# Score products of the prompt attention sent in pairs, turns and outputs of an older unit between them

**Profiler page.** The page is one execution under the profiler, slowest core; times in us unless marked ns, Lnnn a source line. Parts: engine busy times, 40 slices in busy tenths (PEclk is TensorE's granted clock), DMA queues, the critical chain, the costliest instruction groups (busy, mean ns, idle before and its releaser), DMA issues. The chain is left out here.

```text
span 3028.2 us, 45891 instructions
## 1 busy us (share of the span) xinstructions
PE 2946.4 (97%) x17416; PEld 2479.2 (82%) x17416; DVE 1585.8 (52%) x2678; ACT 1268.2 (42%) x2236; POOL 135.2 (4%) x171
## 2 busy tenths in 40 slices
PE   8999999999989999999999999999999999988998
PEld 7888888889977888788888888879999999855786
DVE  3356455564542111443443433368888888644654
ACT  4444344342221001353433433257777777633322
POOL 0000000000000000000000000100000000021321
PEclk9999999999999999999999999999999999999999
DMA  7433443343434231455555555763444444399442
GB/s 256 154 127 104 153 143 118 122 148 126 142 119 167 83 111 62 163 183 201 193 170 191 166 172 173 205 146 84 107 105 111 101 108 108 127 418 409 157 178 104
DMA packets 271991, 470.59 MB, mean 155 GB/s; under 512 B 23785, under 2 KB 124377, under 8 KB 265529
## 3 DMA queue, kind: packets, MB, share of 16 engines
q1 hardware_dynamic: 269761, 468.00, 47.7%
q0 software_dynamic: 2048, 0.14, 0.0%
HBM read 357.45 MB, written 111.34 MB: 155 GB/s over the span
## 5 line engine op out<-in xcount | busy, mean ns | idle before, releaser
L1832 ACT ACTIVATE attn_scores<-attn_scores,attn_lowest 128x1024 f32<-128x1024 f32 (+15 forms) x256 | 306.7, 1202 | 2.7 <-DVE attn_lowest L1890 2.7
L1890 DVE CUSTOM_DVE_ANT_0 attn_scores<-attn_s,region_early 128x1024 f32<-128x1024 f32 (+7 forms) x256 | 216.6, 856 | 91.5 <-PE attn_s L1773 61.7
L238 PE MATMUL pool_acc<-pool_odd_x_hi,pool_wh 128*128 128x512 f32 (+1 forms) x640 | 223.2, 349 | 0.0
L240 PE MATMUL pool_acc<-pool_odd_x_hi,pool_wl 128*128 128x512 f32 (+1 forms) x640 | 222.9, 348 | 0.0
L239 PE MATMUL pool_acc<-pool_odd_x_lo,pool_wh 128*128 128x512 f32 (+1 forms) x640 | 222.9, 348 | 0.0
L238 PE MATMUL outa_acc<-outa_w_hi,outa_g_hi 128*128 128x512 f32 x512 | 201.3, 393 | 10.6 <-DVE outa_w_lo L1061 9.6
L239 PE MATMUL outa_acc<-outa_w_lo,outa_g_hi 128*128 128x512 f32 x512 | 200.1, 391 | 0.0
L238 PE MATMUL pool_acc<-even_x,pool_wh 128*128 128x512 f32 x512 | 200.1, 391 | 0.0
L240 PE MATMUL outa_acc<-outa_w_hi,outa_g_lo 128*128 128x512 f32 x512 | 199.9, 390 | 0.0
L240 PE MATMUL pool_acc<-even_x,pool_wl 128*128 128x512 f32 x512 | 199.2, 389 | 0.0
L239 PE MATMUL pool_acc<-even_x,pool_wh 128*128 128x512 f32 x512 | 199.2, 389 | 0.0
(11 more groups left out here) (287 smaller groups left out, 6771.7 us busy)
## 6 DMA issues: line engine op xcount, KB each, us to landing
pool_wz<-in_w_in_a SPq DMA_DIRECT2D x18, 2048.0 KB, 8.2
pool_wu<-w_mix SPq DMA_DIRECT2D x16, 2048.0 KB, 7.9
region_early<-in_w_kv SPq DMA_DIRECT2D x16, 2048.0 KB, 9.3
region_early<-in_w_in_b SPq DMA_DIRECT2D x16, 2048.0 KB, 8.8
hold_kq<-in_cache_k SPq DMA_DIRECT2D x64, 512.0 KB, 10.0
region_early<-in_cache_v SPq DMA_DIRECT2D x64, 512.0 KB, 9.9
region_early<-gatedT SPq DMA_DIRECT2D x16, 1024.0 KB, 5.4
gatedT<-pool_gates SPq DMA_DIRECT2D x48, 256.0 KB, 2.2
```

The lines of the kernel that those rows point to most:

```text
L238: pe.matmul(out, ah, bh, start=first, stop=False)
L240: return pe.matmul(out, al, bh, start=False, stop=last)
L1832: act.activation(part, part, ACT.Exp, scale=-1.0, bias=low[s][:, x:x + 1], accum_out=sums[s][:, i:i + 1]).then_inc(expd, 1)
L1890: dve.tensor_tensor_reduce(sc[s][:, c, a0:a0 + n], s_ps[idx % 2][:, at0:at0 + n], bias[h % 2][:, b0:b0 + n], -SCALE, low[s][:, x - 2:x - 1 ...
```

**Old kernel.**

| what | value |
|---|---|
| median of 3 runs | 3029.71 us |
| profiled execution | 3029.93 us, span 3028.2 us |
| granted TensorE clock, mean | 0.993 |
| PE busy | 2946.4 us (97%) |
| DVE busy | 1585.8 us (52%) |
| ACT busy | 1268.2 us (42%) |
| L1890 reduce, DVE, x256 of the largest group | 216.6 us |
| L1909 combine, DVE, x128 | 173.0 us |

**Computes.**

```python
def block(args):                      # 128 queries, 8 heads, two score maps each
    qi, start = args
    sc = jnp.einsum('bqhcd,bkhcd->bhcqk', qi.astype(jnp.float32), kf) * SCALE
    dist = (start + jnp.arange(Q_BLOCK, dtype=jnp.float32))[:, None] - kpos[None, :]
    sc = sc - slopes[:, None, None, None] * dist
    sc = jnp.where(dist >= 0, sc, -jnp.inf)
    p = jax.nn.softmax(sc, axis=-1)
    a = p[:, :, 0] - lam * p[:, :, 1]
    return jnp.einsum('bhqk,bkhv->bqhv', a, vf)
```

**Modification.** TensorE's order of the same instructions within a unit is altered. The score products 0 and 1 follow each other, then 2 and 3, then 4 and 5. Output groups 0 and 1 and turn 2 lie between the first two pairs; turns 3 and 4 and output groups 2 and 3 between the last two. The other engines' orders and all waits stay as they are.

```diff
                 turn(u - 2, 0)
                 turn(u - 2, 1)
                 score(u, 0)
-                turn(u - 2, 2)
                 score(u, 1)
                 apply(u - 2, 0)
+                turn(u - 2, 2)
+                apply(u - 2, 1)
                 score(u, 2)
+                score(u, 3)
                 turn(u - 2, 3)
-                score(u, 3)
-                apply(u - 2, 1)
+                apply(u - 2, 2)
                 turn(u - 2, 4)
-                apply(u - 2, 2)
+                apply(u - 2, 3)
                 score(u, 4)
-                apply(u - 2, 3)
                 score(u, 5)
                 apply(u - 2, 4)
```

**Effect.** The kernel needs nearly the same time, 0.4% more.

The changed kernel takes 3042.47 us (median of 6 runs, 3041.02 to 3044.0) against 3029.88 us (6 runs, 3026.99 to 3031.47) for the kernel before: 12.6 us slower, ratio 1.004, interval 1.003 to 1.005.

A forecast was written before the change was run, and what follows sets the result against it. It took TensorE as nearly saturated with VectorE close behind, short units being held by VectorE running without a gap. Losing 1.8 and gaining 1.1 us per head gave 0.7, times eight 5.6: 3029.7+5.6 = 3035 us, range 3022 to 3046.

The forecast's parts named there:

- TensorE is near saturation with VectorE close behind, so only waits can move.: Prompt attention: TensorE 99.0 and VectorE 88.6 us busy out of 100; no instruction added or removed, so only waits move.
- Output group 1 ahead of the third product delays VectorE in N=2 and N=1, and goes straight into the unit, 1.8 us per head.: Short-near units: up to eight matmuls (0.89 us) delay the third score product, losing some 0.6 us in N=2, 1.2 in N=1.
- The fourth product no longer waits for the second reduction, 1.1 us gained per head, most of it 0.3 to 0.5 us each in N=8 and N=7.: Long-near units: pairing the first products removes the fourth's wait, about 0.3 to 0.5 us in N=8 and N=7.
- N=6 to N=3 change little.: Units N=6 to N=3: little of the wait goes, as turns, outputs and VectorE leave less slack there.
- 0.7 us per head, 5.6 us in all.: Sum over a head: 1.8 us lost against 1.1 gained, 0.7 us slower, times eight heads 5.6 us.
- If TensorE alone bounds the short units, the kernel gets 9 us faster.: Rival: added VectorE gap absorbed, only removed waits count, 9 us faster, 3021 us; faster by over 0.2% given 0.23.

**Why the prediction was right in its direction, and where its sum failed.**

A unit is named here by N, the key blocks of its near block; a head runs from N=8 to N=1. Its six score products are reduced by VectorE one after another, and every loss of a unit is the growth of the distance from its first reduction to that of the next unit, per head.

The change makes the kernel 12.6 us slower (3029.88 to 3042.47 us). The main cause is that output groups now stand ahead of score products for which VectorE waits. Output group 1, up to eight matmuls, stands ahead of the third product of a unit, and VectorE waits for that product in the units with a short near block. Moved there alone, in the order of before, it made the kernel 10.6 us slower (3041.69 against 3031.06 us, ratio 1.0038, interval 1.0024 to 1.0052). Output group 3 stands ahead of the fifth product. With the pairs kept, output group 1 early costs 6.5 us, output group 3 early 5.4 us, both 12.6; with both put back the kernel took 3030.36 us against 3030.89.

- *TensorE is near saturation with VectorE close behind, so only waits can move.* Right in the main. Counts are unchanged, and VectorE's idle time in the attention grew from 10.42 to 11.49 us per head. One instruction also took longer, see the last section.
- *Output group 1 ahead of the third product delays VectorE in N=2 and N=1, and goes straight into the unit, 1.8 us per head.* The mechanism is right: idle time before the third reduction, in N=4 to N=1, went from 1.26 to 5.42 us per head. With the new order in only those four units the kernel took 3041.96 us against 3031.06. The size was too large for these two units: N=2 took 0.47 us more and N=1 0.86, together 1.33, not 1.8. It did not go straight in, as part of VectorE's new idle time (1.3 us in each of the two) was covered by shorter waits: in N=2 before the second and the fourth reduction, in N=1 before the fourth and before the first of the next head. The prediction read VectorE as running without a gap behind the third reduction of N=2; the trace of the kernel before has a small one ahead of the fourth (the record before ends at 2365.23, the reduction starts at 2365.37). The last of these shorter waits is no gain, as N=8 gives it back (last section): N=2, N=1 and N=8 together lose 1.53 us.
- *The fourth product no longer waits for the second reduction, 1.1 us gained per head, most of it 0.3 to 0.5 us each in N=8 and N=7.* The wait went, and N=7 gained 0.49 us, but the step failed in N=8, which lost 0.20. The prediction credited the pair and the output groups together, and the output group does it: with output group 1 moved and no pairs N=7 took 9.89 us against 10.31 before, while with pairs and both outputs at their old places it took 10.49, and the fourth product of N=8 still waited 0.42 us. By themselves the pairs take idle time from before the second reduction (3.61 to 0.60 us per head) and hand it back before the third, the sixth and the next unit's first; over the kernel they are worth 0 (ratio 1.0, interval 0.9991 to 1.001). Beside an early output group 1 they do gain, 3 to 4 us (3041.69 us without them, 3037.59 with them).
- *N=6 to N=3 change little.* Missed in part: N=6, 5 and 4 took 0.04, 0.23 and 0.24 us more, N=3 0.06 less. They pay for the fifth product behind output group 3, a move the prediction did not price at all: idle before the fifth reduction is 0.53 us in N=5 and 0.46 in N=6, and was 0. With that product alone put back N=5 and N=4 took 0.22 and 0.28 us less, N=4 then 9.63 against 9.67 before the change, and the kernel took 3037.59 us against 3031.06, so 5 to 6 of the 12.6 us were gone. In the order of before, the same move costs nothing (3031.23 against 3030.89 us). With the pairs it costs 5.4 us even with output group 1 at its old place (3036.47 against 3031.06): the second product, directly behind the first, waits for the last reduction of the unit before, and a late fifth product makes that reduction late. That this wait is the whole of the 5.4 us is not shown.
- *0.7 us per head, 5.6 us in all.* It measured 1.50 per head. The loss named was 0.5 too large, but the 1.1 of gains came out as 0.55 (N=7 and N=3), and 0.71 of losses in N=8, 6, 5 and 4 had been left out: 1.33 + 0.71 - 0.55 = 1.49. That the overpriced loss made up for part of what was left out is luck.
- *If TensorE alone bounds the short units, the kernel gets 9 us faster.* Not so: the short units are bound by the loop in which VectorE waits for a product and the product of the next unit waits for VectorE. With the change TensorE itself stands 0.64 us before the second product of N=1.

**What to carry to other kernels.**

When two engines are both near 90% busy and exchange work through two buffers, price a new order from the side of the engine that is handed the work: what now stands ahead of the product it waits for, at each size that the loop passes through. A wait that an order removes is a gain only if the time does not reappear before a later hand-over, so count one engine's idle time over the whole unit, in each place. And test moves one by one as well as together: the late fifth product was free alone (ratio 1.0002) and the pairs were free alone (ratio 1.0), and the two together cost 5.4 us (ratio 1.0019, interval 1.0009 to 1.0028).

**What was unexpected of the hardware.**

The unit with eight key blocks in its near block (N=8, the first of a head) lost 0.20 us although its waits before the first two reductions shrank by 0.36. The tiny instruction that makes the coefficient (L1904, 128x1, usually 0.22 us) takes far longer there, and only there, while GpSimd scales the bias for the next head. The timeline of the kernel before:

```profile
2381.30 5.37 POOL L1745 TENSOR_SCALAR region_early<-region_early 128x2048 f32<-128x2048 f32 x1 [73.98 <-DVE attn_lowest L1890]
...
2384.38 0.57 DVE L1904 SCALAR_TENSOR_TENSOR attn_coef<-attn_sums,attn_inv,all_neg_lambda 128x1 f32<-128x1 f32 x1
```

and of the kernel after:

```profile
2388.80 5.37 POOL L1745 TENSOR_SCALAR region_early<-region_early 128x2048 f32<-128x2048 f32 x1 [75.54 <-DVE attn_lowest L1890]
...
2391.51 0.94 DVE L1904 SCALAR_TENSOR_TENSOR attn_coef<-attn_sums,attn_inv,all_neg_lambda 128x1 f32<-128x1 f32 x1
```

However early it starts, it ends 3.65 us after GpSimd's instruction starts: 2384.38+0.57-2381.30 before, 2391.51+0.94-2388.80 after, and likewise 3.65 with the pairs kept and both outputs back (2384.61+0.49-2381.45). It is 3.65 or 3.66 us in all six heads of all eight kernels, at lengths from 0.49 to 0.94 us. In the last head, where GpSimd has no bias to scale, it takes 0.22 us in every one of these kernels. GpSimd's instruction is itself started by the last reduction of N=1, so whatever VectorE gains between that and this point in N=8 is lost: the first reduction of N=8 came 0.26 us earlier after it (its raw wait is 0.40 in place of 0.66 us), and the distance to the next unit grew by about as much. By the Trainium skill (SBUF — State Buffer, Who interferes with whom), an instruction of VectorE with two inputs in SBUF contends with one of GpSimd that reads SBUF, and the one that comes second is blocked for the whole of the other. The traces agree that it is blocked, and that the reductions, which read one input from PSUM, are not (1.22 us for 1024 columns beside GpSimd's instruction, as elsewhere). They show it freed 3.65 us in, and not at the end of the 5.37 us that the profile records for GpSimd's instruction; such records are rough. No run was made with GpSimd's instruction moved, so what it costs in all stays open. The growth from 0.57 to 0.94 us is 0.37 us in each of six heads, beside the 1.07 us by which VectorE's idle time grew, of the 1.50 us per head; it is time that shorter waits would otherwise have gained, at most 2.2 us in all.
